# Causal mask by GpSimd inside P, raw copies of the attention sums, and key and query transposes four tiles to a turn

## The chip, the cores and the metric

The kernel runs on the 8 NeuronCores of one Trainium2 chip, two dies of four cores. Each core takes one batch element and computes a whole decoder layer for it; nothing is exchanged between cores. The metric is device time in microseconds of the slowest core, lower is better.

## The reference

One hybrid layer, x of shape (8, 2048, 1024), all in float32. Cut to what matters here:

```python
def moba_attention(q, k, v):      # 8 heads, blocks of 256 keys
    # each query keeps its 3 best fully-past blocks (by q . mean(k)) and its own block
    s_own = where(k_pos <= q_pos, q @ k_own.T * scale, NEG_INF)
    s_sel = where(valid, q @ k_sel.T * scale, NEG_INF)
    p = softmax(concat([s_sel, s_own])); return p @ v

def forgetting_attention(q, k, v, log_f):   # 8 heads
    cum = cumsum(log_f)
    s = q @ k.T * scale + cum[q] - cum[k]
    s = where(k_pos <= q_pos, s, NEG_INF)   # causal mask
    return softmax(s) @ v

def hybrid_layer(x, c, ...):
    sh1, sc1, gt1, sh2, sc2, gt2 = split(silu(c) @ w_ada + b_ada, 6)
    proj = (rms_norm(x) * (1 + sc1) + sh1) @ w_in      # q, k, v of both kinds, forget logits
    o = concat([o_moba, o_fox])
    x = x + gt1 * (o @ w_out)
    u = causal_depthwise_conv3((rms_norm(x) * (1 + sc2) + sh2) @ w_up)
    a, val = split(u, 2)
    return x + gt2 * ((silu(a) * val) @ w_down)
```

## The kernel before

Every engine has a program of its own, written out by hand in order, with semaphores between them; nothing is scheduled by a tool. There are three stages. In the front (about the first 266 us) the modulation, norms, the combined projection, rotary and gates are made. Then comes attention, and after it the ring: output projection, transposes, up projection with convolution, down projection (some 537 us).

**Attention.** All 16 heads (8 MoBA, 8 FoX) run through the same loop of 17 turns each, 272 turns in all (`SLOTS`, `NSL`). Scores are computed transposed, keys on the partitions, for chunks c of 512 queries. A turn n is two PSUM banks of scores, 1024 columns (`HEAD_BANKS`); which (chunk c, key tile j) pairs lie in it depends only on its slot, n modulo 17. In turn n TensorE does, in this order (the loop that ends in line 769):
1. **S(n)**: q times k for the two banks, after exp(n-3) has freed them (three pairs of banks go round). Of a pair on the diagonal (16 per head: in slots 0, 1, 3, 4, 8, 9, 16) the 128x128 triangle gets the mask by one more matmul, the identity times `tribias_b` (-30000 above the diagonal), accumulated into the scores.
2. **T(n)**: in slots 3, 5, 8 and 13, eight transposes of the next head's queries or keys into bank 7 (line 621). VectorE copies the bank to `qt` or `kt` afterwards (line 1165, semaphore `qk_sb`).
3. **PV(n-3)** (`LOOK` is 3): P times V of the turn three back, 8 small matmuls of 65 columns in most turns (64 of V and a column of ones for the softmax sums), into bank 6 (line 769).

ScalarE does nothing in attention but one exp per turn (line 925): 1024 columns of PSUM to one of `NPT` = 5 buffers `pt` in SBUF, semaphore `p_sb`. Matmuls of several places are issued by the helper `mm` and so all carry line 598; tensor_tensor of VectorE carries line 970.

**Chunk ends.** Bank 6 holds the sums of one chunk only. The last keys of chunks 0 to 3 lie in slots 1, 4, 9 and 16. Three turns later VectorE takes the reciprocal of the sums (line 1175) and multiplies bank 6 into `oN` (line 970, 128x256), semaphore `o_sb`. The first PV of the next chunk waits on `o_sb`, since it overwrites the bank. SyncE's queue then transposes finished chunk pairs by DMA into `oT` (line 423).

**Other work in the stage.** SyncE loads w_out in eight pieces (line 410) after head 9, and GpSimd multiplies each with the gate into `woutb` (line 579), then issues three loads of w_up (line 581). SyncE loads the residual x again, 9 tiles when `wout_sb` is 8 (line 415) and 7 when the last key transposes are done (line 419). The out projection starts right behind the last PV in TensorE's order.

Of the kernel before, what the change touches and what calls it, by code (L numbers as in the profile page):

```python
# [29 lines left out]
def build_program():  # L30
# [261 lines left out]
    TJ = {}  # L292
    for hg in range(15):
        for grp in range(4):
            TJ[SLOTS * hg + (3, 5, 8, 13)[grp]] = (hg + 1, grp)
# [147 lines left out]
    def pool_program(e):  # L443
# [11 lines left out]
        e.wait_ge(k_pool, 3)  # L455
        select(res1, ALU.is_ge, NEG, 1, -1).then_inc(k_pool, 1)
        e.wait_ge(k_pool, 6)
        e.tensor_copy(out=tribias_b, in_=res1).then_inc(k_pool, 1)
# [114 lines left out]
        for p_ in range(8):  # L573
            e.wait_ge(wout_in[p_ % 2], 16 * (p_ // 2 + 1))
            if p_ == 0:

                e.wait_ge(pv_ps, 8 * SLOTS)
                e.wait_ge(mod_sb, 12)
            e.tensor_tensor(out=woutb[:, p_, :], in0=stage[p_ % 2], in1=gtb[:, 0:1024], op=ALU.mult).then_inc(wout_sb, 1)  # L579
        for m in range(3):  # L580
            e.dma_start(out=wupb[m], in_=wup_v[:, m]).then_inc(wup_in[m], 16)
# [14 lines left out]
    def pe_program(e):  # L596
# [14 lines left out]
        def qk_transposes(hg, grp):  # L611

            QS, KS, VS, W, h = head_cfg(hg)
            src = QS if grp // 2 == 0 else KS
            if hg == 8 and grp == 0:

                e.wait_ge(gain_sb, 32)
                e.wait_ge(pads, 14)
                e.wait_ge(cum_sb, 27)
            for s_ in range(8):  # L620
                last = e.transpose(out=pbank_bf(7)[0:W, s_ * 128:(s_ + 1) * 128],  # L621
                                   in_=src[:, (grp % 2) * 8 + s_, h, 0:W], identity=ident_b)
            last.then_inc(qk_ps, 1)

        e.wait_ge(k_pool, 15)
# [102 lines left out]
        for n in range(max(NSL + LOOK, TURNS)):  # L728
            if n < NSL:
# [10 lines left out]
                for b_ in range(2):  # L740
                    bank = pbank(2 * ((n + 2) % 3) + b_)
                    o_ = 0
                    for (c, j) in HEAD_BANKS[2 * s_ + b_]:
# [1 line left out]
                        diag = j >= 4 * c
                        last = mm(bank[:, o_:o_ + N], kT[0:W, j * 128:(j + 1) * 128], qT[0:W, q0:q0 + N],
                                  True, not diag)
                        if diag:
                            last = mm(bank[:, o_:o_ + 128], ident_b, tribias_b, False, True)
# [614 lines left out]
```

## Time and profile before

| | us |
|---|---|
| median of 3 runs (1065.4 to 1068.71) | 1066.64 |
| profiled execution, time | 1066.96 |
| profiled execution, span of the slowest core (3) | 1065.4 |
| TensorE matmul busy, of the span | 1005.6 (94%) |
| VectorE busy | 630.8 (59%) |
| ScalarE busy | 566.2 (53%) |
| GpSimd busy | 245.4 (23%) |

The span is counted from the first to the last instruction of a core; the execution's time is 1.56 us longer than the span of its slowest core. Busy shares are means over stages that differ; attention is read by itself below. A matmul's duration in the rows covers its way through the array too, and overlaps with the next one; what a matmul costs is read from the distance between starts. ScalarE's exps overlap in the same way. "PEclk" is the share of TensorE's full clock (2.4 GHz) that was granted.

### The profile page before, as it was taken

What the parts mean: (1) busy time and instruction counts of PE and PEld (TensorE: products, weight loads), DVE (VectorE), ACT (ScalarE), POOL (GpSimd) and SP (SyncE); (2) the same over time, 40 slices, a digit from 0 to 9 for tenths busy, and PEclk for the clock granted to TensorE, in tenths of its full rate; (3) what the DMA queues carried; (4) which work ended last, traced back from release to release, by engine and by line L of the source; (5) the groups of instructions that cost most, each with busy time, mean ns of one, the idle gap of its engine ahead of it and who ended that gap; (6) DMA issues with size and microseconds to landing.
All of it is one profiled execution on the core that took longest, in us unless ns stands there. A gap on an engine that the chain in (4) does not pass through costs nothing.

```text
span 1065.4 us, 21827 instructions; the slowest of 8 cores (1057.6 to 1065.4 us)
## 1 busy us (share of the span) xinstructions
PE 1005.6 (94%) x7646; PEld 543.1 (51%) x7646; DVE 630.8 (59%) x969; ACT 566.2 (53%) x762; POOL 245.4 (23%) x288
## 2 busy tenths in 40 slices
PE   0599999999999999999999999999999999999998
PEld 0455555444666666766555544444444444444443
DVE  2467346678343323323156689984897559866985
ACT  3377335344999999999644644420444014511430
POOL 1134545633000000430000024430233103310330
PEclk9899999999899999999699999999999999999999
DMA  9982447411001111494500034320342103220215
GB/s 252 296 245 60 80 81 120 80 21 21 10 14 22 22 18 22 125 219 111 148 2 1 1 80 119 60 41 1 77 102 40 21 1 100 60 40 8 72 79 237
DMA packets 35081, 82.75 MB, mean 78 GB/s; under 512 B 19488, under 2 KB 19488, under 8 KB 32544
## 3 DMA queue, kind: packets, MB, share of 16 engines
q1 hardware_dynamic: 29648, 55.13, 17.0%
q0 software_dynamic: 5328, 26.23, 14.6%
q8 instruction: 65, 1.06, 0.4%
q14 instruction: 40, 0.33, 0.1%
HBM read 94.99 MB, written 8.39 MB: 97 GB/s over the span
## 4 chain that ended last, share of the span: by engine, by line
PE 79%; DVE 8%; issue 6%; DMA 4%; ACT 2%; DVEq 0%; SPq 0%; ACTq 0%
PE psum L598 68%; PE psum L769 7%; DVE arena L1228 5%; DMA arena<-w_ada 4%; DVE arena L970 2%; PE psum L621 2%; PE psum L647 1%; PE psum L813 1%; ACT arena L925 1%; DVE arena L1175 1%; DVE arena L1219 0%; ACT arena L893 0%; DVE arena L1047 0%; PE psum L711 0%; ACT arena L866 0%
## 5 line engine op out<-in xcount | busy, mean ns | idle before, releaser
L598 PE MATMUL psum<-arena 128*128 128x512 bf16 (+10 forms) x4638 | 898.4, 343 | 47.6 <-DVE arena L1019 36.1
L598 PEld LDWEIGHTS psum<-arena 128*128 128x128 bf16 (+4 forms) x4638 | 390.1, 99 | 448.0 <-issue 72.5
L925 ACT ACTIVATE arena<-psum 128x1024 bf16<-128x1024 f32 x272 | 252.7, 1078 | 10.1 <-PE psum L598 9.1
L1228 DVE SCALAR_TENSOR_TENSOR arena<-psum,arena 128x1023 f32<-128x1023 f32 (+1 forms) x176 | 224.7, 1280 | 32.8 <-ACT arena L962 22.7
L970 DVE TENSOR_TENSOR arena<-psum,arena 128x1024 f32<-128x1024 f32 (+7 forms) x254 | 174.2, 701 | 111.0 <-PE psum L598 94.6
L592 POOL TENSOR_TENSOR arena<-arena 128x1024 bf16<-128x1024 f32 x44 | 107.9, 2452 | 452.9 <-ACT arena L928 248.4
L962 ACT ACTIVATE arena<-psum,arena 128x1024 f32<-128x1024 f32 x88 | 105.8, 1202 | 78.5 <-PE psum L598 63.6
L769 PEld LDWEIGHTS psum<-arena 128*128 128x128 bf16 x2176 | 99.5, 99 | 53.0 <-issue 19.2
L769 PE MATMUL psum<-arena 128*128 128x65 bf16 x2176 | 113.5, 196 | 7.7 <-DVE arena L970 6.4
L961 ACT ACTIVATE arena<-psum 128x2 f32<-128x2 f32 x44 | 7.6, 172 | 185.0 <-PE psum L598 179.7
L1175 DVE RECIPROCAL arena<-psum 128x4 f32<-128x4 f32 x64 | 11.7, 183 | 150.5 <-PE psum L769 150.3
L1047 DVE TENSOR_REDUCE arena<-arena 128x8 f32<-128x512 f32 x64 | 43.6, 682 | 28.2 <-ACT arena L893 28.1
L579 POOL TENSOR_TENSOR arena<-arena 128x1024 bf16<-128x1024 f32 x8 | 18.8, 2357 | 175.2 <-PE psum L769 170.5
L1165 DVE COPY arena<-psum 70x1024 bf16<-70x1024 bf16 (+1 forms) x60 | 41.2, 686 | 17.5 <-PE psum L621 16.3
L928 ACT ACTIVATE arena<-arena 128x1024 f32<-128x1024 f32 x44 | 46.2, 1049 | 9.1 <-DVE arena L1228 9.1
L893 ACT ACTIVATE arena<-psum 128x512 f32<-128x512 f32 x64 | 37.5, 586 | 24.3 <-PE psum L598 23.3
L887 ACT ACTIVATE arena<-arena 128x8 f32<-128x8 f32 x64 | 19.1, 298 | 49.4 <-DVE arena L1047 49.4
L621 PEld LDWEIGHTS psum<-arena 128*72 128x72 bf16 (+1 forms) x512 | 35.0, 114 | 11.7 <-issue 0.8
L621 PE MATMUL psum<-arena 128*72 128x128 bf16 (+1 forms) x512 | 39.9, 221 | 0.0
L1228 DVE SCALAR_TENSOR_TENSOR arena<-arena 128x2 f32<-128x2 f32 x88 | 31.4, 357 | 12.8 <-ACT arena L962 7.8
L934 ACT ACTIVATE arena<-arena 128x1024 bf16<-128x1024 f32 x16 | 16.9, 1057 | 37.4 <-DVE arena L970 37.4
L970 DVE TENSOR_TENSOR arena<-arena 128x1024 bf16<-128x1024 f32 (+8 forms) x53 | 35.4, 667 | 2.2
(89 smaller groups left out, 387.4 us busy)
## 6 DMA issues: line engine op xcount, KB each, us to landing
arena<-x SPq DMA_DIRECT2D x32, 512.0 KB, 11.0
arena<-w_up POOLq DMA_DIRECT2D x22, 512.0 KB, 5.6
arena<-w_down SPq DMA_DIRECT2D x22, 512.0 KB, 4.6
arena<-w_ada SPq DMA_DIRECT2D x4, 2048.0 KB, 30.3
arena<-w_ada POOLq DMA_DIRECT2D x8, 1024.0 KB, 8.0
out<-arena SPq DMA_DIRECT2D x15, 512.0 KB, 2.7
arena<-w_in POOLq DMA_DIRECT2D x6, 1024.0 KB, 8.3
arena<-w_out SPq DMA_DIRECT2D x8, 512.0 KB, 3.7
```

The source lines that it names most:

```text
L592: e.tensor_tensor(out=hT[:, m % NHT, half * HW_:(half + 1) * HW_], in0=ca[uc % 2], in1=cv[uc % 2], op=ALU.mult).then_inc(hT_sb, 1)
L598: return e.matmul(out, lhsT=lhsT, rhs=rhs, start=start, stop=stop)
L621: last = e.transpose(out=pbank_bf(7)[0:W, s_ * 128:(s_ + 1) * 128], in_=src[:, (grp % 2) * 8 + s_, h, 0:W], identity=ident_b)
L769: last = e.matmul(pbank(6)[:, col:col + VW], lhsT=pt[m_ % NPT][:, o_ + qi * 128:o_ + (qi + 1) * 128], rhs=VS[:, j, h, :], start=opens and ...
L893: e.activation(out=sq_s[o % 2], in_=pbank((n - 1) % 4), func=AF.Square).then_inc(sq_sb, 1)
L925: e.activation(out=pt[n % NPT], in_=psum[:, ((n + 2) % 3) * 1024:((n + 2) % 3) * 1024 + 1024], func=AF.Exp).then_inc(p_sb, 1)
L928: e.activation(out=ca[uc % 2], in_=ca[uc % 2], func=AF.Silu).then_inc(act_sb, 1)
L962: e.activation(out=cbuf, in_=ring_buf(u), func=AF.Identity, bias=cbv[:, ch:ch + 1], scale=cw[:, 2, ch:ch + 1]).then_inc(c2_sb, 1)
L970: return e.tensor_tensor(out=out, in0=in0, in1=in1, op=op)
L1047: e.tensor_reduce(out=ss8[o % 2], in_=sq_s[o % 2].rearrange("p (h d) -> p h d", h=8), axis=AX.X, op=ALU.add).then_inc(ss8_sb, 1)
L1165: e.tensor_copy(out=dstT[0:W, half * 1024:(half + 1) * 1024], in_=pbank_bf(7)[0:W, 0:1024]).then_inc(qk_sb, 1)
L1228: return e.scalar_tensor_tensor(out=cbuf[:, c_lo:c_hi], in0=src, scalar=cw[:, q_, ch:ch + 1], in1=cbuf[:, c_lo:c_hi], op0=ALU.mult, op1=AL ...
```

## The change

- The mask matmuls and `tribias_b` go (with three GpSimd instructions that made the table). GpSimd instead zeroes the part above the diagonal in P, after exp, by `affine_select` in place, two 128-column blocks in one instruction where the access pattern allows: 10 instructions per head. PV of a turn with diagonal blocks also waits for them (`msk_sb`).
- PV runs four turns behind S (`LOOK` 4), and there are six `pt` buffers. The two last ones lie where the third w_up buffer is, so w_up pieces 0 and 1 are loaded in turn 4 and piece 2 after the last PV.
- At a chunk's end VectorE copies bank 6 as it is (128x260) to `o_raw` in SBUF, which frees the bank; reciprocal and product are done from the copy one turn later (`on_sb`).
- The 32 transposes per head are spread over eight turns (slots 0, 1, 4, 6, 8, 9, 13, 14), 3 to 5 each; VectorE still copies after every eight.
- The eight products with w_out move from GpSimd to VectorE, in slots 2, 7, 11 and 16 of heads 11 and 12.

```diff
-    NPT = 5
-    pt = [sb(B3.take(2048), 1024, BF16) for _ in range(NPT - 1)]
-    pt.append(sb(t2_o + 3 * 4096, 1024, BF16))
+    NPT = 6
+    pt = [sb(B3.take(2048), 1024, BF16) for _ in range(4)]
+    pt += [sb(t2_o + 8192 + 2048 * q_, 1024, BF16) for q_ in range(2)]
...
+    o_raw = [sb(t2_o + 12288 + 1040 * q_, 260, F32).rearrange("p (q d) -> p q d", q=4) for q_ in range(2)]
...
-    LOOK = 3
+    LOOK = 4
...
+    T_TURNS = [(0, 0, 4), (1, 4, 8), (4, 8, 12), (6, 12, 16), (8, 16, 19), (9, 19, 24),
+               (13, 24, 28), (14, 28, 32)]
+    TJ = {SLOTS * hg + q_: (hg + 1, t0, t1) for hg in range(15) for (q_, t0, t1) in T_TURNS}
...
+    WOUT_AT = {SLOTS * h_ + q_: p_ for p_, (h_, q_) in enumerate(itertools.product((11, 12), (2, 7, 11, 16)))}
... (GpSimd)
+        for n in range(NSL):
+            if n == 4:
+                for m in range(2):
+                    e.dma_start(out=wupb[m], in_=wup_v[:, m]).then_inc(wup_in[m], 16)
+            if DIAG[n]:
+                e.wait_ge(p_sb, n + 1)
+            for (a_, b_) in DIAG[n]:
+                if b_ is None:
+                    select(pt[n % NPT][:, a_:a_ + 128], ALU.is_ge, 0.0, 1, -1).then_inc(msk_sb, 1)
+                else:
+                    two = pt[n % NPT][:, a_:2 * b_ - a_].rearrange("p (b c) -> p b c", b=2)[:, :, 0:128]
+                    e.affine_select(out=two, in_=two, pattern=[[0, 2], [1, 128]], compare_op=ALU.is_ge, fill=0.0, base=0,
+                                    channel_multiplier=-1).then_inc(msk_sb, 1)
... (TensorE)
-                        if diag:
-                            last = mm(bank[:, o_:o_ + 128], ident_b, tribias_b, False, True)
...
+                if DIAG[m]:
+                    e.wait_ge(msk_sb, MASKED[m])
... (VectorE)
-                e.reciprocal(out=rden[k % 2], in_=ob[:, :, 64]).then_inc(den_sb, 1)
...
+                e.tensor_copy(out=o_raw[k % 2], in_=pbank(6)[:, 0:4 * VW].rearrange("p (q d) -> p q d", q=4)).then_inc(o_sb, 1)
...
+            for (hg, c) in (closed(n - LOOK - 1) if n > LOOK else []):
+                k = 4 * hg + c
+                e.wait_ge(o_sb, k + 1)
+                e.reciprocal(out=rden[k % 2], in_=o_raw[k % 2][:, :, 64]).then_inc(den_sb, 1)
```

TensorE, head 1, the scores of slot 8 up to the last scores of slot 9, before (S(8) with its mask, T(8), PV(5) that opens chunk 2, S(9) with four masks):

```order
L598 MATMUL psum<-arena 128x512 [waits p_sb]
L598 MATMUL psum<-arena 128x512
L598 MATMUL psum<-arena 128x128
L621 MATMUL psum<-arena 72x128 [waits qk_sb]
L621 MATMUL psum<-arena 72x128 x7
L769 MATMUL psum<-arena 128x65 [waits p_sb,o_sb]
L769 MATMUL psum<-arena 128x65 x11
L598 MATMUL psum<-arena 128x384 [waits p_sb]
L598 MATMUL psum<-arena 128x128 x3
L598 MATMUL psum<-arena 128x256
L598 MATMUL psum<-arena 128x128
L598 MATMUL psum<-arena 128x256
```

The same place after:

```order
L623 MATMUL psum<-arena 128x512 [waits p_sb]
L623 MATMUL psum<-arena 128x512
L640 MATMUL psum<-arena 72x128 [waits qk_sb]
L640 MATMUL psum<-arena 72x128 x2
L796 MATMUL psum<-arena 128x65 [waits p_sb,msk_sb]
L796 MATMUL psum<-arena 128x65 x3
L623 MATMUL psum<-arena 128x384 [waits p_sb]
L623 MATMUL psum<-arena 128x128
L623 MATMUL psum<-arena 128x256 x2
```

The masks are gone, three transposes instead of eight stand between the scores, and the PV between them is that of turn 4, which waits for GpSimd; the PV that needs bank 6 free comes one turn later.

VectorE, two ends of chunks in the steady loop, before (L1165 copies transposes, the pair L1175 and L970 divides bank 6):

```order
L1165 COPY arena<-psum 72x1024 [waits qk_ps,s_ps]
L1175 RECIPROCAL arena<-psum 128x4 [waits pv_ps,o_sb]
L970 TENSOR_TENSOR arena<-psum,arena 128x4x64 [waits den_sb,oT_in00]
L1165 COPY arena<-psum 72x1024 [waits qk_ps,s_ps]
L1175 RECIPROCAL arena<-psum 128x4 [waits pv_ps,o_sb]
```

And after:

```order
L1202 COPY arena<-psum 128x260 [waits pv_ps,on_sb]
L1192 COPY arena<-psum 72x1024 [waits qk_ps,s_ps]
L1216 RECIPROCAL arena<-arena 128x4 [waits o_sb]
L997 TENSOR_TENSOR arena<-arena 128x4x64 [waits den_sb]
L1202 COPY arena<-psum 128x260 [waits pv_ps,on_sb]
```

What reads bank 6 is one copy now; the division comes behind the copy of the transposes and reads SBUF only.

## Rows read from the trace of the kernel before

**Rows 1.** Span and mean granted clock of the cores

```profile
core 0: 1060.6 us, clock 0.995
...
core 3: 1065.4 us, clock 0.981
...
core 5: 1062.7 us, clock 0.991
core 6: 1061.8 us, clock 0.988
```

**Rows 2.** Busy time by stretch, core 3: us, each engine (x instructions), PEclk, DMA

```profile
320.00:360.00 40.00, 38.72 (x569) 27.89 (x568) 13.40 (x33) 39.57 (x44) 0.00 (x0) 1.00 0.11 22
480.00:512.00 32.00, 29.95 (x432) 21.01 (x433) 9.69 (x24) 31.52 (x35) 0.00 (x0) 1.00 0.53 157
512.00:529.00 17.00, 16.60 (x144) 10.28 (x145) 1.22 (x4) 12.09 (x13) 0.00 (x0) 0.50 0.43 93
```

**Rows 3.** Exps (L925): core 3, core 0, core 6; then core 3 in stretches

```profile
L925 ACT ACTIVATE arena<-psum x272: 1017/1067/1181, 266.7 to 528.4; 128x1024 bf16<-128x1024 f32 x136
...
L925 ACT ACTIVATE arena<-psum x272: 1017/1067/1177, 267.9 to 523.4; 128x1024 bf16<-128x1024 f32 x136
...
L925 ACT ACTIVATE arena<-psum x272: 1017/1067/1181, 268.3 to 524.8; 128x1024 bf16<-128x1024 f32 x136
...
L925 ACT ACTIVATE arena<-psum x14: 1017/1086/1167, 324.9 to 336.7; 128x1024 bf16<-128x1024 f32 x14
...
L925 ACT ACTIVATE arena<-psum x16: 1017/1028/1081, 266.7 to 282.6; 128x1024 bf16<-128x1024 f32 x16
...
L925 ACT ACTIVATE arena<-psum x240: 1017/1076/1181, 282.6 to 506.7; 128x1024 bf16<-128x1024 f32 x120
```

**Rows 4.** Timeline, head 2, slots 8 to 10, core 3: start, length, work, idle before

```profile
306.63 0.66 PE L598 MATMUL psum<-arena 72*128 72x512 bf16 x3
306.98 0.18 DVE L1175 RECIPROCAL arena<-psum 128x4 f32<-128x4 f32 x1 [0.38 <-PE psum L769]
307.13 0.61 PE L621 MATMUL psum<-arena 128*72 128x128 bf16 x8
307.26 0.42 DVE L970 TENSOR_TENSOR arena<-psum,arena 128x256 bf16<-128x256 f32 x1
...
307.83 0.52 PE L769 MATMUL psum<-arena 128*128 128x65 bf16 x12
...
308.19 0.84 PE L598 MATMUL psum<-arena 72*128 72x384 bf16 x8
...
309.11 0.60 PE L598 MATMUL psum<-arena 72*128 72x512 bf16 x2
309.18 1.94 ACT L925 ACTIVATE arena<-psum 128x1024 bf16<-128x1024 f32 x2 [0.18 <-PE psum L598]
...
309.78 0.60 PE L598 MATMUL psum<-arena 72*128 72x512 bf16 x2
```

**Rows 5.** VectorE's instructions by form: count, busy us, mean ns, idle before

```profile
L970 DVE TENSOR_TENSOR arena<-psum,arena 128x256 bf16<-128x256 f32 x64 | 27.2, 425 | 10.0 <-DVE arena L1175 8.3
L970 DVE TENSOR_TENSOR arena<-arena 128x1024 bf16<-128x1024 f32 x22 | 26.8, 1216 | 0.0
```

**Rows 6.** GpSimd's instructions: by form, and shortest/median/longest of L490

```profile
L579 POOL TENSOR_TENSOR arena<-arena 128x1024 bf16<-128x1024 f32 x8 | 18.8, 2357 | 175.2 <-PE psum L769 170.5 <-DMA arena<-w_out 4.8
...
L471 POOL TENSOR_TENSOR arena<-arena 128x256 f32<-128x256 f32 x2 | 1.5, 734 | 0.3 <-DMA arena<-smalls 0.2
...
L445 POOL TENSOR_SCALAR_AFFINE_SELECT arena<-arena 128x128 f32<-128x128 f32 x3 | 0.8, 295 | 0.0
...
L490 POOL TENSOR_TENSOR arena<-arena x32: 307/318/767, 59.6 to 202.4; 128x64 f32<-128x64 f32 x32
```

**Rows 7.** Timeline of ScalarE, core 3, last head

```profile
519.95 1.02 ACT L925 ACTIVATE arena<-psum 128x1024 bf16<-128x1024 f32 x1 [0.27 <-PE psum L598]
521.24 1.02 ACT L925 ACTIVATE arena<-psum 128x1024 bf16<-128x1024 f32 x1 [0.27 <-PE psum L598]
```

**Rows 8.** Timeline, core 0: SyncE's loads of x, first out projection matmuls

```profile
504.35 3.53 SPq L419 DMA_DIRECT2D arena<-x  x7
...
525.22 10.09 PE L598 MATMUL psum<-arena 128*128 128x512 bf16 x46
```

**Rows 9.** Busy time by stretch, core 0

```profile
520.00:525.00 5.00, 3.71 (x68) 2.86 (x69) 0.12 (x1) 4.52 (x5) 0.00 (x0) 1.00 0.13 26
```

More of the change, by code:

```diff
@@ L1 @@
+import itertools
 import numpy as np
@@ L290, in build_program @@
             first_job.setdefault((n // SLOTS, job[2]), job)
[L292 to L295, printed above, removed]
+    T_TURNS = [(0, 0, 4), (1, 4, 8), (4, 8, 12), (6, 12, 16), (8, 16, 19), (9, 19, 24),
+               (13, 24, 28), (14, 28, 32)]
+    TJ = {SLOTS * hg + q_: (hg + 1, t0, t1) for hg in range(15) for (q_, t0, t1) in T_TURNS}
     TURNS = max(TJ) + 1
-    t_before = {n: sum(1 for n_ in TJ if n_ < n) + 4 for n in TJ}
+    DIAG = []
+    for n in range(NSL):
+        offs = []
+        for b_ in range(2):
+            o_ = b_ * 512
+            for (c, j) in HEAD_BANKS[2 * (n % SLOTS) + b_]:
+                if j >= 4 * c:
+                    offs.append(o_)
+                o_ += min(512, 512 * (c + 1) - 128 * j)
+        DIAG.append([])
+        while offs:
+            a_ = offs.pop(0)
+            b_ = offs[0] if offs and 2 * offs[0] - a_ <= 1024 else None
+            if b_ is not None:
+                offs.pop(0)
+            DIAG[n].append((a_, b_))
+    MASKED = list(itertools.accumulate(len(d) for d in DIAG))
+    WOUT_AT = {SLOTS * h_ + q_: p_ for p_, (h_, q_) in enumerate(itertools.product((11, 12), (2, 7, 11, 16)))}
     def span(c, j):
@@ L454, in pool_program @@
         select(tri_f, ALU.is_ge, 0.0, 1, -1).then_inc(k_pool, 1)
[L455 to L458, printed above, removed]
+        e.wait_ge(k_pool, 4)
         e.tensor_copy(out=ident_b, in_=ident_f).then_inc(k_pool, 1)
@@ L572, in pool_program @@
                         gain(n - 3)
[L573 to L581, printed above, removed]
+        for n in range(NSL):
+            if n == 4:
[10 more added lines that the diff above has]
+                                    channel_multiplier=-1).then_inc(msk_sb, 1)
+        e.wait_ge(pv_ps, NSL)
+        e.dma_start(out=wupb[2], in_=wup_v[:, 2]).then_inc(wup_in[2], 16)
         for uc, (m, half) in enumerate(UNITS):
@@ L609, in ada, with qk_transposes @@
             return last
-        def qk_transposes(hg, grp):
+        def qk_transposes(hg, t0, t1):
             QS, KS, VS, W, h = head_cfg(hg)
[L614 to L625, printed above, removed]
+            for t_ in range(t0, t1):
+                last = e.transpose(out=pbank_bf(7)[0:W, (t_ % 8) * 128:(t_ % 8 + 1) * 128],
+                                   in_=(QS, KS)[t_ // 16][:, t_ % 16, h, 0:W], identity=ident_b)
+            return last
+        e.wait_ge(k_pool, 12)
         e.wait_ge(k_dve, 2)
@@ L744, in pe_program @@
                         q0, N = span(c, j)
[L745 removed]
                         last = mm(bank[:, o_:o_ + N], kT[0:W, j * 128:(j + 1) * 128], qT[0:W, q0:q0 + N],
[L747 to L749 removed]
+                                  True, True)
                         o_ += N
@@ L752, in pe_program @@
             if n in TJ:
-                e.wait_ge(qk_sb, t_before[n])
-                qk_transposes(*TJ[n])
+                hg, t0, t1 = TJ[n]
+                if hg == 8 and t0 == 0:
+                    e.wait_ge(gain_sb, 32)
+                    e.wait_ge(pads, 14)
+                    e.wait_ge(cum_sb, 27)
+                if t0 % 8 == 0:
+                    e.wait_ge(qk_sb, 4 * hg + t0 // 8)
+                last = qk_transposes(hg, t0, t1)
+                if t1 % 8 == 0:
+                    last.then_inc(qk_ps, 1)
             m = n - LOOK
```

32 lines of the change are left out of this document (18 added, 14 removed).

## Prediction

> **What bounds the kernel now.** I began with the cores. Undisturbed ones take 1060.6 to 1062.7 us; the slowest, core 3, takes 1065.4 at a lower mean clock [rows 1]. Next, busy time by stretch: in the middle of attention TensorE (38.72 of 40 us) and ScalarE (39.57 of 40) both look full [rows 2]. Which one sets the pace is told by the starts of the exps. In a stretch of head 3 and 4 without a visible delay 14 exps start between 324.9 and 336.7, 13 distances, **0.908 us each** [rows 3]. TensorE can go faster: its scores of one turn start at 309.11, those of the next at 309.78 [rows 4], 0.67 us for scores plus eight PV matmuls. So in plain turns ScalarE is the bound, by 0.24 us a turn, and TensorE waits for it.
>
> Over all of attention ScalarE is slower than that. The 272 exps of core 3 start between 266.7 and 528.4 [rows 3]: 261.7 us, against 271 x 0.908 = 246.1. **The excess is 15.6 us, and only that can be gained in this stage.** By stretch, from the same group: head 0, 15 distances in 15.9 us instead of 13.6, 2.3 lost; from 282.6 to 506.7, 239 distances in 224.1 instead of 217.0, **7.1 lost**, 0.5 a head; from 506.7 to 528.4, 17 distances in 21.7 instead of 15.4, 6.3 lost. The last loss is core 3's alone for the most part: the granted clock is 0.50 (1.2 GHz) there from 512 to 529, while TensorE was busy all through (16.60 of 17 us), and had been busy before it fell (29.95 of 32) [rows 2]. Core 0 needs 255.5 us (excess 9.4), core 6 needs 256.5 (excess 10.4) [rows 3].
>
> Where the 0.5 us a head goes is seen in slots 8 and 9 [rows 4]. S(8) starts at 306.63, eight transposes at 307.13, but PV(5) only at 307.83, since it needs bank 6: VectorE's reciprocal began at 306.98, its product at 307.26 and ran 0.42. Then S(9) with four masks, eight matmuls from 308.19, 0.84 long; and only then exp(9), at 309.18, having waited for TensorE. Four things stand in one line: transposes, the bank's release, the masks, and more scores. Each is touched by the change.
>
> **The change part by part.**
>
> *Mask matmuls, 16 a head, removed.* S(9) has four score matmuls and four masks in 0.84 us; a plain S has two matmuls in 0.60 [rows 4]. That is 0.24 for six more instructions, so 0.04 each at least, 0.1 at most (the clock at 1.2 GHz). 16 of them: 0.6 to 1.6 us of TensorE a head. On the path lie only those of S(8) and S(9), five, 0.2 us of the delay.
>
> *Transposes, moved, not removed.* Eight take from 307.13 to before PV at 307.83, by their own length 0.61, so about 0.06 to 0.08 each. In slot 8 three are left, five more come in slot 9 behind S(9), so 0.3 to 0.4 us leaves the place ahead of S(9). TensorE's need over the two turns is then S(8) 0.43, T 0.2, PV(4) 0.15, S(9) 0.5: 1.3 us, against 1.82 that two exps last. With three pairs of banks it needn't even be kept in one turn.
>
> *Raw copy.* Before, the bank was held by 0.18 + 0.42 us and a wait between them, 306.98 to 307.68, 0.70 us. A copy of 260 columns isn't in the trace; the nearest is the product of 256 from PSUM at 425 ns [rows 5]. I take 0.43 (bounds 0.3 and 0.6). In TensorE's order S and transposes of the next turn stand between the last PV of a chunk and the first of the next, 0.43 + 0.2 to 0.4 us, so the wait falls to 0 to 0.1. VectorE gets some 64 x 0.4 = 26 us more in all, of which nothing is on the path: it is busy 13.40 of 40 us [rows 2].
>
> *Masks on GpSimd.* The nearest row of the same kind is the 128x128 select at 295 ns; for the double blocks (256 columns) it doesn't show one, and two-input work of 256 columns is 734 ns [rows 6]. I take 0.5 for a double, 0.3 for a single. The worst turns, 9, 16 and 0, have two instructions: 0.8 to 1.5 us behind exp. PV(n) stands behind S(n+4), which waits for exp(n+1); so TensorE comes to it 0.9 + 0.43 = 1.3 us after exp(n), about when the mask is ready. If the mask is late it costs nothing up to a point: S(n+5) may start 1.8 us after exp(n) and must be done 3.6 us after it. So PV(n) may start as late as 3.6 - 0.43 - 0.25 = 2.9 us. GpSimd instructions get longer beside VectorE: L490 is 318 ns in the middle and 767 at worst [rows 6]. Even 0.45 us on top of 1.5 stays under 2.9. Sum over a head: 10 x 0.3 to 0.73, 3 to 7 us of 15.4. Cost in the loop: 0.
>
> The Trainium skill ("GPSIMD Engine Reference", Key points) says that the engine shares its SBUF interfaces with VectorE and contends with instructions in a 2-port mode or with two SBUF inputs, which the longest L490 bears out; the product from `o_raw` is of that kind now, with its two SBUF inputs, where it read PSUM before. By that rule masks behind a chunk's end grow, and 2.9 us is still the point.
>
> *The end of attention.* There nothing covers the masks. Exp(271) is followed by two selects and two hand-overs before the last PV: 0.8 + 0.3 = **1.1 us lost** (0.6 to 1.9), where before PV followed at once. The raw copy adds nothing, since out projection starts behind PV.
>
> *Products with w_out on VectorE.* A product of 1024 columns from SBUF is 1216 ns on VectorE [rows 5], 2357 on GpSimd [rows 6]. Eight, one at a time in slots without a copy, at 13.40 of 40 busy: hidden. Were VectorE to wait there for a load, bank 6 would be held; it has 2 and 3 turns to the next chunk's end. On SyncE's queue the transposes of heads 10 and 11 stand behind the last w_out piece, which now waits for slot 7 of head 12. They are needed by VectorE in head 14 only, 25 us later.
>
> *Loads.* The three w_up loads have 80 us and more before their use. The seven x tiles now start behind slot 14 instead of 13 of head 14. On core 0 they are issued from 504.35, out projection begins at 525.22 [rows 8], and the DMA share is down to 0.13 from 520 on [rows 9]: 5 us of room, of which 1.5 are taken.
>
> *Start.* The first head loses 2.3 us, at 1.2 GHz and with the eight transposes of slot 3 in the way. Transposes of slots 0 and 1 now fall where TensorE waits for the front anyway, the first PV comes one turn later and five masks go. I take 1.1 of the 2.3 (0.3 to 2).
>
> **The sum**, for core 3 with its low clock again in the last head: start 1.1; heads 1 to 14, 7.1 less a rest of 0.3 = 6.8 (5 to 7.1, since the smallest remedy, masks alone, wouldn't reach slot 9 and the largest can't pass 0.908 a turn); last head: a turn at 1.2 GHz lasts from 519.95 to 521.24, 1.29 us [rows 7], scores and PV alone, which stays; 17 us at 1.2 GHz hold 13 such turns, 13 x 0.38 = 4.9 of the 6.3, so 1.4 can go; end -1.1. Together **8.2 us**. 1066.96 - 8.2 = 1058.8; the profiled time is 0.3 above the median, so 1058.4.
>
> **The rivals.**
>
> *A: no core falls to 1.2 GHz in the last head.* Then core 6, the one that begins latest, sets the time: excess 10.4 less a rest of 1.5, less the end's 1.1: 1061.8 - 7.8 = 1054.0, plus 1.56: **1055.5**. For it: seven of eight cores didn't fall. Against: three runs of before all lie at 1065.4 or above, over the 1064.3 that core 5 would give, so something of the kind came each time; and TensorE now has less to do there. The Trainium skill ("TensorE: Matmul & The Clock Gate", Part 1) has the clock fall after idling and stay up under activity; by that rule core 3, busy as it was, should have kept 2.4 GHz, and the time would be this rival's. The trace disagrees for one core of eight, so I don't lean on it.
>
> *B: slower.* The clock falls on one core in the middle of attention, because TensorE does less there, and stays. Place: plain turns, slots 10 to 12. Price: 1.29 - 0.91 = 0.38 us a turn. It eats the gain from 8.2 / 0.38 = 22 turns beyond the 13 of before, 28 us at 1.2 GHz. Five heads at it (85 turns, 32 us) would be **1091**. For it: matmuls go from a stage where the clock already fell once. Against: at the start of attention it rose again within the first head, and in the middle it held on all cores read.
>
> *C: no difference.* ScalarE is the bound, and the 0.5 us a head come back elsewhere: masks later than 2.9 us, or the delays of slot 9 turn into such of PV. Time **1066**. Against: 2.9 us against at most 1.95.
>
> *D: x tiles or transposes late for the out projection*: 1 to 4 us back, 1060 to 1062.
>
> **How the numbers follow.** Forecast 0.5, A 0.27, B 0.08, C 0.06, D and smaller gains than summed 0.09. Time 1058.4. With the bounds (start 0.8, masks at the end 0.8, another core than 3 at the low clock +2) the forecast alone is 1056 to 1062; the range takes A in and most of D: 1054 to 1063. Differences under 0.3%, 3.2 us, can't be told from none here. Faster by more needs 1063.4 or less: 0.85. Within: 0.07. Slower: 0.08.
>
> **What would show it.** Right: exps 0.91 apart through slots 5 to 10, middle heads under 217.5 us for the 239 distances; no TensorE wait on bank 6 of more than 0.1 us; selects of 0.3 and 0.5 us; about 1 us between last exp and last PV; the rest after attention still 537. Wrong: TensorE waiting for GpSimd in the loop, a granted clock of 0.5 in heads 1 to 14, VectorE waiting for w_out loads, or out projection waiting for DMA.

## Result and profile after

The changed kernel takes 1062.9 us (median of 12 runs). In the same comparison the kernel before takes 1069.75 us, 3 us more than the three runs shown ahead, so the ratio is the number to read: **0.9934, interval 0.9918 to 0.9951**. That is 7.0 us of 1066.64; the forecast was 8.2, a ratio of 0.9923 (1058.4 us, range 1054 to 1063). Runs at 1093 us and more occur with both kernels and are left out of the ratio.

The profiled execution took 1061.81 us, its slowest core 1060.3. Another core is the slowest now, 7 instead of 3 [rows 1]. Span and mean granted clock of the cores after:

```profile
core 0: 1057.7 us, clock 0.988
...
core 3: 1057.8 us, clock 0.986
core 4: 1059.6 us, clock 0.987
core 5: 1060.0 us, clock 0.986
core 6: 1058.2 us, clock 0.989
core 7: 1060.3 us, clock 0.987
```

The exps (L952 now) of core 7: all 272; the first 17; and the 240 of heads 1 to 14, which answer to the last row of [rows 3]. Columns as there (duration min/median/max, first and last start).

```profile
L952 ACT ACTIVATE arena<-psum x272: 1019/1580/1735, 269.8 to 521.4; 128x1024 bf16<-128x1024 f32 x136
...
L952 ACT ACTIVATE arena<-psum x17: 1019/1023/1086, 269.8 to 287.4; 128x1024 bf16<-128x1024 f32 x17
...
L952 ACT ACTIVATE arena<-psum x240: 1019/1590/1735, 286.5 to 505.9; 128x1024 bf16<-128x1024 f32 x120
```

The 239 distances between 286.5 and 505.9 take 219.4 us. Before they took 224.1. On all eight cores the number is 219.4 or 219.5 after and 224.1 to 225.1 before, so this is the change's effect and not one core's luck. A single exp looks longer (median 1590 ns against 1076), though they follow one another faster: they overlap more. The distance counts, not the duration.

By stage, in us; the sums by core use the same five cuts as the prediction:

| | forecast | core 3, before to after | slowest core, before (3) to after (7) |
|---|---|---|---|
| first exp at | 0 | 266.65 to 267.79: +1.1 | 266.65 to 269.81: +3.2 |
| head 0 | -1.1 | 15.90 to 14.53: -1.4 | 15.90 to 16.69: +0.8 |
| heads 1 to 14 | -6.8 | 224.15 to 219.49: -4.7 | 224.15 to 219.42: -4.7 |
| last 17 distances | -1.4 | 21.74 to 15.37: -6.4 | 21.74 to 15.46: -6.3 |
| last exp to the end | +1.1 | 537.0 to 540.6: +3.6 | 537.0 to 538.9: +1.9 |
| sum | -8.2 | -7.6 | -5.1 |

The first exp starts between 265.0 and 268.3 before and between 266.5 and 269.8 after, by core; in the experiments it lies between 264.5 and 273.0. No run ties this to the change.

The groups of the page that answer to [rows 5, 6] (busy us, mean ns | idle time before them):

```profile
L952 ACT ACTIVATE arena<-psum 128x1024 bf16<-128x1024 f32 x272 | 250.3, 1463 | 2.9 <-PE psum L623 2.5
...
L796 PE MATMUL psum<-arena 128*128 128x65 bf16 x2176 | 111.4, 194 | 4.9 <-POOL arena L467 2.7
...
L1202 DVE COPY arena<-psum 128x260 f32<-128x260 f32 x64 | 27.5, 430 | 76.4 <-PE psum L796 76.4
L603 POOL TENSOR_SCALAR_AFFINE_SELECT arena<-arena 128x256 bf16<-128x256 bf16 x96 | 40.9, 434 | 116.6 <-ACT arena L952 116.6
...
L467 POOL TENSOR_SCALAR_AFFINE_SELECT arena<-arena 128x128 bf16<-128x128 bf16 (+1 forms) x66 | 22.4, 340 | 74.8 <-ACT arena L952 74.8
```

The raw copy lasts 0.430 us, as estimated. The selects are short, also the double ones (0.41 us; the means here hold four long ones a core, of which more below). And slots 8 and 9, which cost most before [rows 4], run like this (timeline, core 7, head 9):

```profile
418.80 0.59 PE L623 MATMUL psum<-arena 70*128 70x512 bf16 x2
...
419.23 0.33 PE L640 MATMUL psum<-arena 128*70 128x128 bf16 x3
...
419.39 0.28 PE L796 MATMUL psum<-arena 128*128 128x65 bf16 x4
...
419.71 0.60 PE L623 MATMUL psum<-arena 70*128 70x384 bf16 x4
419.85 0.43 DVE L1202 COPY arena<-psum 128x260 f32<-128x260 f32 x1 [0.53 <-PE psum L796]
...
420.14 0.45 PE L640 MATMUL psum<-arena 128*70 128x128 bf16 x5
...
420.43 0.53 PE L796 MATMUL psum<-arena 128*128 128x65 bf16 x12
```

S(8) to S(9) takes 0.91 us instead of 1.56. The bank is copied from 419.85 to 420.28 while TensorE works on scores and transposes, and PV(5) starts at 420.43 without a wait.

### The profile page after: what moved, and what is told of

The parts are those of the page before. It is cut to its first block, busy times and chain, and to the rows that moved or that the text cites. A ratio compares the mean times of both kernels' runs of the same rounds, so it can differ in the third digit from the quotient of the medians.

```text
span 1060.3 us, 21822 instructions; the slowest of 8 cores (1056.1 to 1060.3 us)
## 1 busy us (share of the span) xinstructions
PE 991.7 (94%) x7390; PEld 530.7 (50%) x7390; DVE 663.1 (63%) x1041; ACT 563.3 (53%) x762; POOL 286.4 (27%) x437
## 3 DMA queue, kind: packets, MB, share of 16 engines
q1 hardware_dynamic: 29648, 55.13, 17.1%
## 4 chain that ended last, share of the span: by engine, by line
PE 71%; ACT 8%; issue 8%; DVE 7%; DMA 5%; SPq 0%; POOL 0%; ACTq 0%; DVEq 0%; POOLq 0%
PE psum L623 63%; ACT arena L952 7%; DVE arena L1267 5%; DMA arena<-x 5%; PE psum L796 4%; PE psum L640 2%; DVE arena L997 1%; PE psum L666 1%; PE psum L840 1%; ACT arena L893 1%; DVE arena L1258 0%; PE psum L730 0%; POOL arena L467 0%; ACT arena L920 0%; DVE arena L1074 0%
## 5 line engine op out<-in xcount | busy, mean ns | idle before, releaser
L623 PE MATMUL psum<-arena 128*128 128x512 bf16 (+9 forms) x4382 | 880.0, 349 | 58.7 <-DVE arena L1046 37.8
L623 PEld LDWEIGHTS psum<-arena 128*128 128x128 bf16 (+4 forms) x4382 | 370.4, 99 | 457.6 <-issue 88.1
L952 ACT ACTIVATE arena<-psum 128x1024 bf16<-128x1024 f32 x272 | 250.3, 1463 | 2.9 <-PE psum L623 2.5
L1267 DVE SCALAR_TENSOR_TENSOR arena<-psum,arena 128x1023 f32<-128x1023 f32 (+1 forms) x176 | 224.5, 1280 | 33.1 <-ACT arena L989 22.9
L617 POOL TENSOR_TENSOR arena<-arena 128x1024 bf16<-128x1024 f32 x44 | 108.0, 2453 | 384.3 <-ACT arena L955 248.6
L997 DVE TENSOR_TENSOR arena<-psum,arena 128x1024 f32<-128x1024 f32 (+6 forms) x190 | 147.0, 794 | 100.4 <-PE psum L623 93.9
L796 PEld LDWEIGHTS psum<-arena 128*128 128x128 bf16 x2176 | 96.3, 98 | 42.1 <-issue 11.1
L796 PE MATMUL psum<-arena 128*128 128x65 bf16 x2176 | 111.4, 194 | 4.9 <-POOL arena L467 2.7
L997 DVE TENSOR_TENSOR arena<-arena 128x256 bf16<-128x256 f32 (+8 forms) x125 | 72.0, 584 | 12.3 <-DVE arena L1216 8.6
L1202 DVE COPY arena<-psum 128x260 f32<-128x260 f32 x64 | 27.5, 430 | 76.4 <-PE psum L796 76.4
L603 POOL TENSOR_SCALAR_AFFINE_SELECT arena<-arena 128x256 bf16<-128x256 bf16 x96 | 40.9, 434 | 116.6 <-ACT arena L952 116.6
L640 PEld LDWEIGHTS psum<-arena 128*72 128x72 bf16 (+1 forms) x512 | 42.7, 114 | 19.6 <-issue 1.3
L640 PE MATMUL psum<-arena 128*72 128x128 bf16 (+1 forms) x512 | 49.9, 221 | 0.0
L467 POOL TENSOR_SCALAR_AFFINE_SELECT arena<-arena 128x128 bf16<-128x128 bf16 (+1 forms) x66 | 22.4, 340 | 74.8 <-ACT arena L952 74.8
```

Of the source, the lines that this page charges most:

```text
L603: e.affine_select(out=two, in_=two, pattern=[[0, 2], [1, 128]], compare_op=ALU.is_ge, fill=0.0, base=0, channel_multiplier=-1).then_inc(ms ...
L617: e.tensor_tensor(out=hT[:, m % NHT, half * HW_:(half + 1) * HW_], in0=ca[uc % 2], in1=cv[uc % 2], op=ALU.mult).then_inc(hT_sb, 1)
L623: return e.matmul(out, lhsT=lhsT, rhs=rhs, start=start, stop=stop)
L640: last = e.transpose(out=pbank_bf(7)[0:W, (t_ % 8) * 128:(t_ % 8 + 1) * 128], in_=(QS, KS)[t_ // 16][:, t_ % 16, h, 0:W], identity=ident_b)
L796: last = e.matmul(pbank(6)[:, col:col + VW], lhsT=pt[m_ % NPT][:, o_ + qi * 128:o_ + (qi + 1) * 128], rhs=VS[:, j, h, :], start=opens and ...
L952: e.activation(out=pt[n % NPT], in_=psum[:, ((n + 2) % 3) * 1024:((n + 2) % 3) * 1024 + 1024], func=AF.Exp).then_inc(p_sb, 1)
```

## Experiments

Each kernel is the changed one with the edit shown. "Middle" is the time of the 239 distances of heads 1 to 14 (219.4 after, 224.1 before); "rest" is the time from the last exp to the end of the core (537.0 before). Both come from the starts of the exps.

**Masks back on TensorE (e1).** TensorE adds `tribias_b` again, GpSimd does no select.

```diff
-                        last = mm(bank[:, o_:o_ + N], kT[0:W, j * 128:(j + 1) * 128], qT[0:W, q0:q0 + N], True, True)
+                        last = mm(bank[:, o_:o_ + N], kT[0:W, j * 128:(j + 1) * 128], qT[0:W, q0:q0 + N], True, not diag)
+                        if diag:
+                            last = mm(bank[:, o_:o_ + 128], ident_b, tribias_b, False, True)
```

> The changed kernel with the causal mask back on TensorE as a matmul into the scores in every head; GpSimd has no selects; all else stays. Read are the 239 distances between the exps of turns 16 and 255 (before 224.1 to 225.1 us, after 219.4) and the time from the last exp's start to the end of the kernel (before 537.0, after 538.3 to 540.6). My theory (several parts relieve one line, S(8) to S(9)): the masks of slots 8 and 9 cost 0.2 to 0.4 us a head again, the 239 distances grow by 0 to 3 us, to 219.5 to 222.5; and the stretch behind the last exp falls back to 537.0 to 537.5 on every core, since no select stands ahead of the last PV. Rival (the masks were the whole gain): the 239 distances go back to 224. Rival for the end (something else than the selects costs it, such as the raw copy or the loads): it stays at 538.3 or more.

The exps of heads 1 to 14, core 0:

```profile
L963 ACT ACTIVATE arena<-psum x240: 1017/1447/1627, 284.6 to 503.4; 128x1024 bf16<-128x1024 f32 x120
```

Ratio 0.9925 [0.9898, 0.9951], not to be told from the changed kernel's. Middle 218.8 to 219.5, rest 537.0 to 537.8. So in the loop the masks on GpSimd bring nothing, and at the end they cost 1.2 us in the mean of cores 5 to 7 of the changed kernel and 2.8 in that of the others.

**Without the raw copy (e2).** Reciprocal and product read bank 6 again, at the old place in VectorE's order.

```diff
-                e.tensor_copy(out=o_raw[k % 2], in_=pbank(6)...).then_inc(o_sb, 1)
+                e.reciprocal(out=rden[k % 2], in_=ob[:, :, 64]).then_inc(den_sb, 1)
+                tt(oN[p_ % 2][...], ob[:, :, 0:64], rden[k % 2]..., ALU.mult).then_inc(o_sb, 1)
```

> The changed kernel without the raw copy: reciprocal and product read bank 6 when the chunk closes, and the bank is free after the product, as before the change; all else stays. Bank 6 is held 0.7 us instead of 0.43. My theory: with masks gone and five instead of eight transposes at slot 9 there is room for that; 239 distances 219.4 to 221.5 us, the end of attention unchanged at 538.3 to 540.6. Rival (the release of the bank was the main thing): 223 or more.

Ratio 0.9983 [0.9963, 1.0002]. Middle 221.8 to 221.9 on five cores: 2.4 us of the gain are gone. Cores 0, 3 and 7 take 222.8 to 223.9; their clock falls to 1.2 GHz for 3.4 to 6.9 us in head 12. The rest is 537.7 to 538.7. Cores 1, 4 and 5 fall to 1.2 GHz in the last head for 17.1 us and lose 5.1 there, as core 3 did before. TensorE's waits on bank 6 (core 0: us in total, times, longest):

```profile
PE psum L796 <- DVE arena L997: 20.3, 56, 0.7
```

In the changed kernel PV (L796) waits for GpSimd and for the raw copy as follows; only the second line is bank 6 (core 7; core 0 has the same numbers):

```profile
PE psum L796 <- POOL arena L467: 2.7, 3, 1.3
...
PE psum L796 <- DVE arena L1202: 0.9, 3, 0.4
```

**Old transposes (e3).** Eight at a time in slots 3, 5, 8, 13.

```diff
-    T_TURNS = [(0, 0, 4), (1, 4, 8), (4, 8, 12), (6, 12, 16), (8, 16, 19), (9, 19, 24),
-               (13, 24, 28), (14, 28, 32)]
+    T_TURNS = [(3, 0, 8), (5, 8, 16), (8, 16, 24), (13, 24, 32)]
```

> The changed kernel with the transposes back at eight a turn in slots 3, 5, 8 and 13. My theory: eight transposes ahead of S(9) cost 0.3 us more there and 0.1 to 0.3 at slots 4 and 6; 239 distances 220 to 224 us. Rival (the transposes' place doesn't matter once PV runs four turns behind): 219.4 within 0.5. The first head, at 1.2 GHz, should lose 1 us more than after if the early transposes helped there (1.0 to 1.2 us lost on cores whose clock is low for 6.8 us).

Ratio 0.9978 [0.9962, 0.9994], middle 223.7 to 223.9: 4.4 of the 4.7 us are gone, though the raw copy is there. The exps of heads 1 to 14 and TensorE's waits for the copy, core 0:

```profile
L951 ACT ACTIVATE arena<-psum x240: 1017/1067/1168, 285.8 to 509.6; 128x1024 bf16<-128x1024 f32 x120
...
PE psum L795 <- DVE arena L1201: 18.9, 58, 0.7
```

The copy of the sums frees the bank sooner than the division, but the PV that needs it also comes sooner: its cover was the spread transposes. Head 0 takes 15.8 to 16.0 us on the five cores at 1.2 GHz for 6.8 us, against 14.5 to 15.3 on such cores of the changed kernel: that is what the early transposes give there.

**PV three turns behind (e6).** The masks stay on GpSimd.

```diff
-    LOOK = 4
+    LOOK = 3
```

> The changed kernel with PV three turns behind S instead of four (six P buffers stay). TensorE comes to PV(n) 0.5 us after exp(n), a select pair is done 0.7 to 0.9 us after it. My theory: TensorE waits 0.2 to 0.5 us for GpSimd in turns with diagonal blocks, most of it taken up by its slack, 239 distances 220 to 223 us, with waits of PV for GpSimd of 10 us or more in all (after: 2.7). Rival (the fourth turn isn't needed): 219.4 within 0.5.

Ratio 0.9937 [0.9918, 0.9955], middle 220.6 to 220.8. TensorE waits for the masks now as well as for the copy:

```profile
PE psum L796 <- DVE arena L1202: 10.3, 33, 0.5
PE psum L796 <- POOL arena L603: 4.4, 14, 0.9
PE psum L796 <- POOL arena L467: 3.8, 13, 1.3
```

**Raw copy and spread transposes alone (e10).** Masks on TensorE as in e1, and `LOOK` 3, `NPT` 5.

```diff
-    NPT = 6
+    NPT = 5
...
-    LOOK = 4
+    LOOK = 3
```

> Raw copy and spread transposes with the rest of attention as it was before: masks on TensorE, PV three turns behind, five P buffers. The w_out products stay on VectorE. My theory by now (the two parts carry the gain, masks and depth next to nothing): 239 distances 219 to 221 us, 537.0 to 537.8 behind the last exp, ratio 0.992 to 0.994. Rival (the fourth turn and the sixth buffer are needed as soon as GpSimd is out of it too): 223 or more.

Ratio 0.9938 [0.992, 0.9956], middle 221.7 to 222.6 on seven cores; core 1 takes 224.7, with 3.4 us at 1.2 GHz in head 14 behind a stop of 1.41. Two parts keep almost half of the gain. The four kernels with raw copy and spread transposes make a square:

| middle, us | masks on TensorE | masks on GpSimd |
|---|---|---|
| PV three turns behind | 221.7 to 222.6, core 1 left out (e10, five P buffers) | 220.6 to 220.8 (e6) |
| PV four turns behind | 218.8 to 219.5 (e1) | 219.4 to 219.6 (after) |

The step from three to four turns is worth 3.0 us in the mean with masks on TensorE. (e10 has also one P buffer less; no run parts the two, but the waits for the copy, 9.0 us here and 10.3 in e6 with six buffers, are of one size.) I had seen in it only the cover for the masks. It also moves the PV that opens chunk 2 from slot 8 to slot 9, behind four scores and five transposes instead of two and three: TensorE waits 9.0 us for the copy in e10 (core 0, 30 times) and not at all in e1.

**The changed kernel again (e8),** on the chip of e5, e7 and e9, as their measure.

> The changed kernel itself again, as the reference for the runs of this group on the same chip. Expected: ratio to the kernel before 0.993 to 0.994; 239 distances 219.4 us; 538.3 to 540.6 us behind the last exp's start; no core at 1.2 GHz within the last head.

Ratio 0.9943 [0.9924, 0.9963], middle 219.4 to 219.6, rest 538.5 to 540.5. It repeats.

**Only the last turn's masks on TensorE (e5, and once more as e12).**

```diff
+    def pe_mask(n):
+        return n == NSL - 1
+    DIAG = [[] if pe_mask(n) else d_ for n, d_ in enumerate(DIAG)]
...
+                        diag = j >= 4 * c and pe_mask(n)
```

> The changed kernel with only the last of the 272 turns masked on TensorE; GpSimd masks all others. My theory: the 239 distances stay at 219.4, and the stretch behind the last exp falls from 538.3 to 540.6 us to 537.0 to 537.8 on every core, 1.5 us for the two selects and their hand-overs and 1.7 more on cores whose clock fell at the start of the out projection, which should not fall now. Rival (the raw copy or w_up's third load costs it): it stays above 538.3.

> The changed kernel with only the last turn masked on TensorE, the same kernel as the earlier run of that kind, beside the variant with earlier products. Expected: 239 distances 219.4, 537.4 to 537.9 behind the last exp, ratio 0.991 to 0.992.

Ratios 0.9917 [0.9902, 0.9932] and 0.9901 [0.9883, 0.9919], middle 219.4 to 219.6, rest 537.5 to 538.1 on all cores: 1.0 us less than on cores 5 to 7 of the changed kernel, 2.6 less than on the others. The end of attention in the changed kernel, core 3 (timeline):

```profile
517.18 1.72 ACT L952 ACTIVATE arena<-psum 128x1024 bf16<-128x1024 f32 x1
...
518.12 0.41 PE L796 MATMUL psum<-arena 128*128 128x65 bf16 x8 [0.50 <-ACT arena L952]
519.02 0.41 POOL L603 TENSOR_SCALAR_AFFINE_SELECT arena<-arena 128x256 bf16<-128x256 bf16 x1 [5.65 <-ACT arena L952]
519.38 0.29 POOL L467 TENSOR_SCALAR_AFFINE_SELECT arena<-arena 128x128 bf16<-128x128 bf16 x1
...
519.82 0.60 PE L796 MATMUL psum<-arena 128*128 128x65 bf16 x8 [1.29 <-POOL arena L467]
...
520.23 1.04 PE L623 MATMUL psum<-arena 128*128 128x512 bf16 x2
```

And with the last turn's masks on TensorE (e5, core 3):

```profile
516.73 0.41 PE L807 MATMUL psum<-arena 128*128 128x65 bf16 x8 [0.32 <-ACT arena L963]
517.64 0.41 PE L807 MATMUL psum<-arena 128*128 128x65 bf16 x8 [0.51 <-ACT arena L963]
518.00 1.24 PE L631 MATMUL psum<-arena 128*128 128x512 bf16 x5
```

The changed kernel waits 1.29 us for the selects with nothing behind. Then the granted clock falls, in the first out projection matmuls; busy time by stretch, core 3, of the changed kernel and of e5 (columns as in [rows 2]):

```profile
519.00:523.00 4.00, 3.18 (x15) 1.48 (x16) 1.03 (x3) 0.00 (x0) 1.20 (x3) 0.60 0.00 0
...
519.00:523.00 4.00, 4.00 (x21) 1.80 (x19) 1.28 (x2) 0.00 (x0) 0.15 (x1) 1.00 0.82 125
```

It falls so for 3.4 us on cores 0 to 4, whose rest is 539.8 to 540.6, and not on 5 to 7 (538.3 to 538.9). In e5 and e12 the wait is gone, and no core falls there. The other profiles say the same: with the wait and the clock at 2.4 GHz ahead of it, 24 of 37 cores fall (5 of 8 here, 6 in e8, 8 in e3, 5 in e6, none of 5 in e2); in the eight runs whose last turn has no selects, none of 64. The Trainium skill ("TensorE: Matmul & The Clock Gate", Part 1) has the clock fall after idling: by that rule the extra 1.6 us belong to the wait, and these traces agree, except that 13 of the 37 cores with the same wait kept 2.4 GHz.

**w_out products on GpSimd (e9: masks on TensorE; e7: masks as in e5, products between the selects).**

```diff
-                tt(woutb[:, p_, :], stage[p_ % 2], gtb[:, 0:1024], ALU.mult).then_inc(wout_sb, 1)
... (GpSimd)
+            e.tensor_tensor(out=woutb[:, p_, :], in0=stage[p_ % 2], in1=gtb[:, 0:1024], op=ALU.mult).then_inc(wout_sb, 1)
```

> Masks as matmuls on TensorE in all heads, the eight w_out products back on GpSimd (which has nothing else then); raw copy, spread transposes, four turns and six buffers stay. It is the candidate to beat both kernels. My theory: with masks on TensorE the 239 distances were 218.8 to 219.5, of which 1.6 to 1.9 us come from VectorE's w_out products ahead of a raw copy (slots 2 and 7, delays at slots 1 and 10); so 217.0 to 217.8 now, 537.0 to 537.8 behind the last exp, and a time 1.5 to 2 us under that of masks on TensorE alone, 3 us under the changed kernel's: ratio 0.990. Rival (the products cost nothing, the delays are those of the w_out and x loads): 218.8 or more stays.

> The changed kernel with the last turn masked on TensorE and the w_out products on GpSimd, one at a time between its selects (slots 5, 10, 13 of heads 11 and 12, slots 5 and 10 of head 13). My theory: no select is stretched beside a wide VectorE product any more (1.5 and 1.7 us there, 0.41 and 0.29 elsewhere), the delays at slots 4, 5 and 10 of heads 11 and 12 go: 239 distances 217.8 us, 537.0 to 537.8 behind the last exp. Ratio 0.990. Rival (GpSimd's 2.36 us products hold up its own selects, and PV waits): 219.4 or more. The x loads start up to 6 us later than in the changed kernel; if they come too late for the out projection the end grows by up to 2 us.

e9: ratio 0.9934 [0.9918, 0.995]. Middle 218.8 to 220.3 on the four cores that keep 2.4 GHz, none under what e1 has, and 221.7 to 222.8 on the other four. e7: 0.9996 [0.9975, 1.0017], the whole gain gone. Its middle is 221.5 to 222.5 on cores 0, 1 and 5, and 224.5 to 227.5 on the others, whose clock falls for 6.8 to 13.7 us in heads 13 and 14; core 0 falls in the last head. So the products themselves cost 2.1 to 3.1 us, and the falls the rest. What happens in e7, core 5, head 11:

```profile
448.55 2.35 POOL L620 TENSOR_TENSOR arena<-arena 128x1024 bf16<-128x1024 f32 x1 [0.53 <-ACT arena L971]
448.65 2.54 DVE L1016 TENSOR_TENSOR arena<-arena 128x256 bf16<-128x256 f32 x1 [0.17 <-DVE arena L1227]
...
451.11 0.41 DVE L1221 COPY arena<-psum 128x260 f32<-128x260 f32 x1
...
451.67 0.53 PE L815 MATMUL psum<-arena 128*128 128x65 bf16 x12 [1.33 <-DVE arena L1221]
```

The division from `o_raw`, 0.43 us elsewhere, takes 2.54 beside GpSimd's product and ends when that has ended; the raw copy is queued behind it, and TensorE waits 1.33 us for the bank. This comes in heads 11, 12 and 13 of every core. The changed kernel has the reverse, VectorE's w_out product against the selects (core 7):

```profile
444.80 1.71 POOL L467 TENSOR_SCALAR_AFFINE_SELECT arena<-arena 128x128 bf16<-128x128 bf16 x1
...
445.15 1.21 DVE L997 TENSOR_TENSOR arena<-arena 128x1024 bf16<-128x1024 f32 x1
...
446.66 0.40 PE L796 MATMUL psum<-arena 128*128 128x65 bf16 x8 [0.69 <-POOL arena L467]
```

A select of 0.29 us takes 1.71, and PV waits 0.69. Each core has four such selects, of 1.50 and 1.71 us. The Trainium skill ("SBUF — State Buffer", SBUF: two separate sides) calls the port pair of the two engines an exclusive lock, held for a whole instruction, which a VectorE instruction with two SBUF inputs needs too. In both directions the traces agree that the short instruction ends only when the long one has ended. They do not show that the first to start keeps the pair: this select is recorded 0.35 us ahead of the product and still ends 0.15 behind it (the starts of GpSimd are rough).

**w_out products moved to quiet slots (e11, with e5's edit).** The loads come one pair of heads earlier.

```diff
-    WOUT_AT = {... enumerate(itertools.product((11, 12), (2, 7, 11, 16)))}
+    WOUT_AT = {... enumerate(itertools.product((8, 9, 10, 11), (14, 16)))}
...
-            if pr == 5:
+            if pr == 4:
```

> The changed kernel with the last turn masked on TensorE, and with the eight w_out products of VectorE in slots 14 and 16 of heads 8 to 11 (loads of w_out two heads earlier), where neither selects nor raw copies are due. My theory: a wide VectorE product of two SBUF operands (1.21 us) and a GpSimd instruction keep each other waiting, and it also holds up the raw copy; away from both, no select lasts over 0.6 us and 1.2 to 1.7 us of the delays at slots 4, 5 and 10 of heads 11 and 12 go: 239 distances 217.7 to 218.3, 537.0 to 537.8 behind the last exp, ratio 0.990. Rival (the loads themselves cost it, through the memory): 219.4 stays, with the delays at other places.

**Ratio 0.9891 [0.9871, 0.991]**, the fastest here, and clearly ahead of the changed kernel; against e5 and e12 the intervals overlap. Middle 218.5 to 218.7 on seven cores and 219.1 on core 4, so 0.9 us are back; by the distances of core 7 the changed kernel loses 1.6 in heads 11 and 12, where its products lie. The long selects are gone on six cores; cores 4 and 7 have one of 0.65 us. The loads move too, and no run moves the products alone; for the select and the wait of 0.69 us the rows above show the product beside them. The exps of core 0, heads 1 to 14:

```profile
L963 ACT ACTIVATE arena<-psum x240: 1105/1652/1732, 281.2 to 499.8; 128x1024 bf16<-128x1024 f32 x120
```

**The same with all masks on TensorE (e13).**

```diff
     def pe_mask(n):
-        return n == NSL - 1
+        return True
```

> The variant with w_out products in slots 14 and 16 of heads 8 to 11, with the masks on TensorE in all heads, so that GpSimd has nothing in attention. It asks whether masks on GpSimd are worth anything once the rest is right. My theory: masks on TensorE cost 0 to 0.3 us in the 239 distances (alone they gave 218.8 to 219.5 against 219.4), so 218.0 to 219.0 here against 218.5, 537.0 to 537.8 behind the last exp, ratio 0.989 to 0.991, not to be told from the variant with selects. Rival (selects relieve TensorE where it is late): 220 or more.

Ratio 0.9945 [0.9925, 0.9965], middle 219.0 to 220.1 on four cores and 222.8 to 224.6 on the other four, whose clock falls in head 13. TensorE stands still on every core at the same place, inside PV of slot 6, and where the clock falls it does so behind this; timeline of core 0:

```profile
472.93 0.60 PE L631 MATMUL psum<-arena 70*128 70x512 bf16 x2
...
475.60 0.22 PE L807 MATMUL psum<-arena 128*128 128x65 bf16 x2 [2.08 <-ACT arena L963]
```

The exp named had long been done. The stops last 0.7 to 3.2 us by core and come while the loads of x run. At this place TensorE stops in e9 too, on six cores for 1.0 to 2.1 us, with the same TensorE program; in e1, whose program is the same and whose x loads begin 10 to 14 us later (core 0), it does not. But in e11 the x loads begin as early as here, and the place has no such stop; and cores 1 and 3 of e9 stop for 1.0 us in head 11 as well, ahead of the x loads. On core 0 a transfer of 16 KB on the instruction queue starts at 473.11, just before the stop. On core 3 one starts at 476.32, and the stop is from 477.8 to 478.8; e1 and e11 have such a transfer in this stretch without a stop. That TensorE's own code arrives late behind the x loads is a guess; no run isolates it, and the cause **stays open**. So e13 does not answer what it was run for, whether the selects are worth anything once the products are out of the way: its four cores at 2.4 GHz hold such a stop each. The Trainium skill ("Runtime: NRT & Kernel Launch", Instruction fetch mechanics) has engines fetch code in 16 KiB blocks through queues of their own, mostly hidden; no run here shows what delays a block.

## Why the prediction was right or wrong

**Right: the bound and where the excess lay.** ScalarE's pace holds in every kernel (0.904 us by the median distance; the 0.908 of the prediction holds small delays), and the gain is in the delays of slots 6 and 9. Of the signs named, the short selects (0.29 and 0.41 us), 0.9 us from the last exp to the last PV, and no wait for w_out or x loads are there; TensorE waits for the copy of bank 6 three times only, in heads 10 to 12, 0.4 us at most, where 0.1 was named. The places and waits that rivals B, C and D name did not show; the smaller gain that stands with D among the chances did, in the middle and in head 0.

**Missed: "a rest of 0.3" in the middle.** By the prediction's own 0.908 the rest is 219.4 - 217.0 = 2.4 (3.4 by 0.904), so the term was 4.7 and not 6.8; the sign "under 217.5" failed. The step that failed is "Eight, one at a time ...: hidden" for the w_out products. I weighed 1.2 us against VectorE's idle time, but not against what it locks out. Heads 11 and 12 lose 1.6 us: a select of 1.71 us, and raw copies queued behind a product. Moving the products and their loads gave 0.9 back (e11). Of the rest, 0.5 us lie in head 10 (0.39 in slot 10) and 0.1 to 0.2 in each of heads 3 to 9 (0.10 in slot 15); their causes are not tested. I had named the shared interfaces and applied them only to the division from `o_raw`, whose 0.43 us hardly hurt; the eight long products are of the same kind. So TensorE does wait for GpSimd in the loop, 0.7 us twice, a sign named as wrong.

**Missed: the parts.** Each was argued as a share of one line and they do not add: from the changed kernel, taking out the raw copy costs 2.4 us, the spread transposes 4.4, the fourth turn 1.2, the masks on GpSimd 0 in the middle, 8.0 in all for a gain of 4.7. The 0.2 us a head ascribed to the masks come nearest with PV three turns behind (1.5 us in all in the mean, e10 to e6, which differ by a P buffer too).

**Undersized: the end, 1.1 (0.6 to 1.9).** Core by core, 1.3 to 1.9 us on cores 5 to 7 and 2.5 to 3.8 on the others, where the clock falls behind the wait. I priced the wait, not what TensorE's idling did to the matmuls behind it.

**The case taken for the last head did not come.** No core of the changed kernel fell there (nor in e8), so rival A's condition held: 6.3 us went instead of 1.4. Its 1055.5 did not follow: A let 1.5 us of excess stand over all of attention, and core 7 kept 5.5 (269.81 to 521.38 is 251.6, less 246.1), 2.4 in the middle and 3.1 in head 0, where its clock was low for 10.2 us. It also began 1.5 us later than A's core and lost 0.8 more at the end.

**Head 0, -1.1,** came on cores 0 to 3 (0.6 to 1.4 us) and, by 0.5, on core 4; cores 5 to 7 lost 0.1 to 1.1, with 10.2 to 13.7 us at 1.2 GHz there against 6.8 before. Core 7 among them sets the time, so the term is missing from it. The early transposes do bring about what was forecast, as e3 shows; why the clock stays low longer on some cores, before the change never and in most later runs on some, is not shown.

So the forecast of 8.2 is near the 7.0 of the ratio partly by luck: its errors compensate. Of the profiled pair, 5.1 apart, the differences are: last head 4.9 more than forecast; middle 2.1, head 0 1.9, end 0.8 less; start 3.2 later.

Why the clock falls in the last head on one core before and on three in e2 is not settled. Both hold bank 6 through the division, and both fall beside a wait for it (0.67 us at 512 on core 3 before), but the cores that keep 2.4 GHz have the same wait; and core 0 of e7 falls there with the raw copy in place. That the change removed this fall, worth 4.9 us more than forecast, is seen but not explained.

## What to carry over

When several small delays stand in one line in front of the bound engine, test them as a set: here taking the spread transposes out brought 4.4 of the 4.7 us back, with all other parts in place, since the wait moves to the next thing. A wide instruction with two SBUF inputs on VectorE, or a product on GpSimd, is not hidden by idle time if the other engine's short work is on the path: put it where that has none. What is moved behind the last producer of a stage has no cover at the stage's end; treat the last turn apart, which was worth 1.0 to 2.6 us here, while the masks' move inside the loop was worth nothing.

## What was not expected of the hardware

- A short instruction of VectorE or GpSimd ends only behind a long one of the other, both ways: 0.43 becomes 2.54 us, 0.29 becomes 1.71 us.
- Behind a wait of 1.29 us at the end of a stage TensorE went to 1.2 GHz on five cores of eight (24 of 37 over all runs), for about 1.6 us more than the wait itself.
- TensorE stopped for 0.7 to 3.2 us in the middle of independent matmuls, on all eight cores of e13 at one place of its program; the cause is open.
